# The gate products of a recurrence, taken from high and low parts of both operands

## The diff under test

Both operands of the gate products are split as the large weights are: ScalarE copies the block weights and `xr` into fp32r tiles (`lru_w`, `lru_x`), VectorE subtracts for their low parts, and each of the four products becomes three fp32r matmuls on 256 columns. ScalarE's copy of the weights is at offset 1, its copy of `xr` and both of VectorE's subtractions at offset 2. The gate products now wait for both subtractions. The transfer of the block weights waits for the split of the previous ones instead of the previous gate products.

```diff
+        lru_w = sb("lru_w", [P, 2, 2, 2, P], M0 + 89 * 256, F32R)
+        lru_x = sb("lru_x", [P, 2, 2, T], M0 + 105 * 256 + 64, F32R)
...
                 def gates_():
-                    pe.wait_ge(rg_in, at(32, m, 32))
-                    pe.wait_ge(lru_taps, at(3, m, 3))
+                    pe.wait_ge(lru_w_lo, at(1, m, 1))
+                    pe.wait_ge(lru_x_lo, at(1, m, 1))
...
-                            ins = mm(psM[:, j, b * T:(b + 1) * T], lru["rg"][:, j, b], lru["xr"][:, b], start=True, stop=True)
+                            for w_part, x_part in ((0, 0), (0, 1), (1, 0)):
+                                ins = mm(psM[:, j, b * T:(b + 1) * T], lru_w[:, j, b, w_part], lru_x[:, b, x_part],
+                                         start=w_part + x_part == 0, stop=w_part == 1)
...
+            def gate_weights_hi(kind, m):
+                act.wait_ge(rg_in, at(32, m, 32))
+                for j in range(2):
+                    ins = nc.scalar.activation(lru_w[:, j, :, 0], L["rg"][:, j], ACT.Copy)
+                ins.then_inc(lru_w_hi, 1)
+
+            def gate_input_hi(kind, m):
+                act.wait_ge(lru_taps, at(3, m, 3))
+                nc.scalar.activation(lru_x[:, :, 0], L["xr"][:], ACT.Copy).then_inc(lru_x_hi, 1)
...
-                        "lru": {0: [conv0_], 3: [gelu_square], 5: [gate_tanh], 7: [exps, gelu_tanh], 9: [lru_root], 10: [lru_hi]},
+                        "lru": {0: [conv0_], 1: [gate_weights_hi], 2: [gate_input_hi], 3: [gelu_square], 5: [gate_tanh], 7: [exps, gelu_tanh], 9: [lru_root], 10: [lru_hi]},
...
+            def gate_weights_lo(kind, m):
+                dve.wait_ge(lru_w_hi, at(1, m, 1))
+                for j in range(2):
+                    ins = V.tensor_tensor(lru_w[:, j, :, 1], L["rg"][:, j], f32(lru_w[:, j, :, 0]), ALU.subtract)
+                ins.then_inc(lru_w_lo, 1)
+
+            def gate_input_lo(kind, m):
+                dve.wait_ge(lru_x_hi, at(1, m, 1))
+                V.tensor_tensor(lru_x[:, :, 1], L["xr"][:], f32(lru_x[:, :, 0]), ALU.subtract).then_inc(lru_x_lo, 1)
...
-                        "lru": {1: [taps], 6: [log_a], 8: [decay_sq], 9: [recurrence, gated_y], 10: [lru_lo]},
+                        "lru": {1: [taps], 2: [gate_weights_lo, gate_input_lo], 6: [log_a], 8: [decay_sq], 9: [recurrence, gated_y], 10: [lru_lo]},
...
                 if is_zero(m):
                     pool.wait_ge(pe_units, U0["mq"])
-                wait(pe=side_count("lru", m, "pe", None))
+                else:
+                    pool.wait_ge(lru_w_lo, m)
```

More of the change, by code:

```diff
@@ L284, in hybrid_layer_kernel @@
         lru_conv0, lru_taps = sem("lru_conv0"), sem("lru_taps")
+        lru_w_hi, lru_w_lo, lru_x_hi, lru_x_lo = sem("lru_w_hi"), sem("lru_w_lo"), sem("lru_x_hi"), sem("lru_x_lo")
         gate_ready = sem("gate_ready")
```

## The program it belongs to

```python
def rg_lru(x, w_a, b_a, w_x, b_x, lam):        # x is xr, after the convolution
    b, s, w = x.shape
    xb = x.reshape(b, s, LRU_BLOCKS, LRU_BLOCK_DIM)
    r = jax.nn.sigmoid(jnp.einsum('bsni,nij->bsnj', xb, w_a) + b_a).reshape(b, s, w)
    i_gate = jax.nn.sigmoid(jnp.einsum('bsni,nij->bsnj', xb, w_x) + b_x).reshape(b, s, w)
    log_a = LRU_C * r.astype(jnp.float32) * jax.nn.log_sigmoid(lam.astype(jnp.float32))
    a = jnp.exp(log_a)
    u = jnp.sqrt(-jnp.expm1(2.0 * log_a)) * (i_gate * x).astype(jnp.float32)
    ...
```

## Where the time went without the edit

| | |
|---|---|
| median of three runs | 1623.04 us |
| profiled execution | 1623.35 us, its span 1621.6 us |
| TensorE (PE) busy | 1616.1 us, 100% of the span |
| weight loads (PEld) busy | 1390.7 us, 86% |
| VectorE (DVE) busy | 1052.3 us, 65% |
| ScalarE (ACT) busy | 869.1 us, 54% |
| chain that ended last | PE 97% |
| granted TensorE clock | 9 tenths or more in all 40 slices |
| stretch 231.5 to 256.0 us (an instance) | PE 24.50, DVE 21.07, ACT 17.55 us busy |

### One profiled run, no edit

One profiled execution on the slowest core, in us unless ns is written; L12 is line 12 of the kernel. 1 busy time (PEld: TensorE's weight loads), 2 busy tenths in 40 slices (PEclk: granted clock), 3 DMA queues, 4 the chain that ended last, 5 costly groups with the idle time before them and its releaser, 6 DMA issues.

```text
span 1621.6 us, 24765 instructions
## 1 busy us (share of the span) xinstructions
PE 1616.1 (100%) x8564; PEld 1390.7 (86%) x8564; DVE 1052.3 (65%) x1257; ACT 869.1 (54%) x1192; POOL 25.6 (2%) x30
## 2 busy tenths in 40 slices
PE   9999999999999999999999999999999999999999
PEld 7888888888888888888888888888888888888887
DVE  6865688655656575564755777777777777544443
ACT  6665676466545554555554655555555555433332
POOL 0000121000000000000000000000000000000000
PEclk9999999999999999999999999999999999999999
DMA  8554455655455556555565555655555655565663
GB/s 341 193 194 146 160 171 192 243 191 163 162 184 196 190 181 198 190 190 192 186 196 183 181 182 182 207 190 183 197 181 182 207 191 186 203 203 193 205 207 115
DMA packets 85281, 309.59 MB, mean 191 GB/s; under 512 B 9832, under 2 KB 10352, under 8 KB 84976
## 3 DMA queue, kind: packets, MB, share of 16 engines
q1 hardware_dynamic: 83952, 303.14, 55.7%
q0 software_dynamic: 1136, 5.78, 1.0%
q10 hardware_dynamic: 144, 0.01, 0.0%
HBM read 306.78 MB, written 2.11 MB: 190 GB/s over the span
## 4 chain that ended last, share of the span: by engine, by line
PE 97%; DMA 1%; DVE 1%; SPq 0%; ACT 0%; issue 0%
PE psG L373 94%; PE psM L373 2%; DMA raw<-w_units 1%; DVE W L1035 1%; PE psM L458 0%; PE psM L611 0%; ACT W L676 0%; PE psM L494 0%; PE psM L492 0%; SPq L355 0%; SPq L334 0%; DVE sq_mem L1263 0%; DVE mem_v L1040 0%; DVE sq_mem L1261 0%; DVE sq_x L1258 0%
## 5 line engine op out<-in xcount | busy, mean ns | idle before, releaser
L1035 DVE TENSOR_TENSOR W<-raw,W 128x1024 fp32r<-128x1024 f32 x566 | 688.0, 1228 | 375.4 <-ACT W L676 373.0
L373 PE MATMUL psG<-X,W 128*128 128x512 f32 (+1 forms) x4864 | 845.3, 336 | 0.0
L373 PEld LDWEIGHTS psG<-X,W 128*128 128x128 f32 x4864 | 740.9, 188 | 101.1
L676 ACT ACTIVATE W<-raw 128x1024 fp32r<-128x1024 f32 x566 | 589.8, 1054 | 390.3 <-PE psG L373 373.7
L373 PE MATMUL psG<-W,hidden 128*128 128x512 f32 x1056 | 239.5, 389 | 0.0
L373 PEld LDWEIGHTS psG<-W,hidden 128*128 128x128 f32 x1056 | 198.1, 188 | 41.1
L373 PE MATMUL psG<-W,X 128*128 128x512 f32 x768 | 178.7, 392 | 0.0
L373 PEld LDWEIGHTS psG<-W,X 128*128 128x128 f32 x768 | 143.4, 188 | 29.5
L684 ACT ACTIVATE low<-psG 128x512 f32<-128x512 f32 x100 | 59.7, 597 | 147.5 <-PE psG L373 147.5
L373 PE MATMUL psG<-Y,W 128*128 x768 | 133.1, 335 | 0.0
L373 PEld LDWEIGHTS psG<-Y,W 128*128 128x128 f32 x768 | 116.9, 188 | 15.9
(11 more groups left out here) (191 smaller groups left out, 553.5 us busy)
## 6 DMA issues: line engine op xcount, KB each, us to landing
raw<-w_units SPq DMA_DIRECT2D x566, 512.0 KB, 3.3
xs<-xT SPq DMA_DIRECT2D x4, 512.0 KB, 9.4
x_tok<-x_rows POOLq DMA_DIRECT2D x1, 2048.0 KB, 12.9
mem_raw<-first_data SPq DMA_DIRECT2D x3, 512.0 KB, 5.1
mem_raw<-memT SPq DMA_DIRECT2D x3, 512.0 KB, 7.7
out<-x_tok POOLq DMA_DIRECT2D x3, 512.0 KB, 3.8
lru_rg<-w_rg POOLq DMA_DIRECT2D x8, 128.0 KB, 4.1
c_all<-c_rows POOLq DMA_DIRECT2D x1, 1024.0 KB, 7.2
```

What stands on the lines that cost most here:

```text
L373: return nc.tensor.matmul(*a, skip_group_check=True, **kw)
L676: nc.scalar.activation(slots_of(u)[:, s, :, 0], raw[:, s], ACT.Copy).then_inc(hi_done, 1)
L1035: V.tensor_tensor(slots_of(u)[:, s, :, 1], raw[:, s], f32(slots_of(u)[:, s, :, 0]), ALU.subtract).then_inc(lo_done, 1)
```

## Expected

TensorE was taken to set the time. Three times 1.5 us, less 0.4 us, plus some 0.1 us of signalling each time, gave 4.4 us more and 1627.4 us, with 8 chances in 10 for 1624.6 to 1630.8 us.

## On the chip

Change in run time: +0.2%.

The changed kernel takes 1626.41 us (median of 14 runs, 1626.08 to 1627.04) against 1622.93 us before (14 runs, 1622.48 to 1624.92). The ratio is 1.002, with a 95% interval of 1.0013 to 1.0028: slower by 3.5 us, or 0.21%. The profiled execution took 1626.41 us.

A forecast was written before the change was run, and what follows sets the result against it.

The forecast's parts named there:

- What bounds the kernel: Whole span: TensorE, busy throughout with 97% of the chain that ended last, keeps any gain or loss in the total.
- Who holds it up: VectorE's queue: split and previous low part of Y delay the two subtractions to 234.1 to 234.3 us; TensorE stands about 1.5 us.
- How often: Gate products of four instances: the last three stall; the first, without a previous low part, has time to spare.
- The size of the stall: TensorE before the gate products: 1.5 us per stall, three times, plus some 0.1 us of signalling each time.
- The gain of the products: Gate products on TensorE: twelve matmuls at 0.12 us take 1.44 instead of 1.54 us; 0.4 us gained in all.
- The sum: Whole kernel: three times 1.5 us, less 0.4 us, plus some 0.1 us of signalling each time, gives 4.4 us.
- The rival with slow weight loads: Gate products: weight loads hold each 256-column matmul at 0.19 us, 0.8 us more per instance, near 1630.5 us.
- The rival with an earlier VectorE: VectorE reaches the subtractions over 1 us earlier against TensorE; the products' gain offsets most of the stall: about 1624 us.

## Review

### Why the prediction was right, and which of its terms were off

The main cause of the slowdown is that TensorE stands still in front of the gate products of three of the four instances, 1.55, 1.55 and 1.29 us by the trace, until VectorE has made the low parts. With the products placed one unit later, no product waits and the kernel takes 1623.31 us instead of 1626.41 (1622.78 to 1622.93 before the change). The forecast was 1627.4 us: 1623.04 plus three stalls of 1.6 us, less 0.4 us for cheaper products.

- **What bounds the kernel: right.** TensorE was 97% of the chain that ended last, so each microsecond it lost in the recurrence stayed. Nothing was recovered behind it: from the first unit after the fourth products to the end of the span it is 1363.6 us before and 1363.4 us after, and the 0.2 us between them belongs to the products, as told below.
- **Who holds it up: right.** The prediction said that VectorE comes to the two subtractions only after the split of the unit and the previous instance's low part of Y, about 1.5 us too late. The trace of the changed kernel shows just this order without a gap, ending at 209.28 us, with TensorE starting at 209.53. The rest of VectorE's order was as before: from its last wait to the low part of Y 7.20 us passed before the change (201.18 to 208.38) and 7.21 after it (200.10 to 207.31). With the subtractions moved ahead of the low part of Y each wait was 0.6 us shorter. That these are queues in strict order is also what the Trainium skill says ("PSUM — Partial Sum Buffer", section "Engine vs sequencer instructions": VectorE and ScalarE work first in, first out, and matmuls keep program order). This case agrees: one place in VectorE's order was worth 0.60 us of TensorE's wait.
- **How often: right.** Three instances wait, the first does not: no steps of a previous instance stand in its way, and its subtractions end at 175.92 + 0.69 = 176.6 us, 7.8 us before TensorE gets there. Nor did one wait spare the next: the second was as long as the first, 1.55 us.
- **The size of the stall: a little low.** Three times 1.5 us and 0.1 us of signalling made 4.8 us. No row of the kernel before showed the signalling; after the change TensorE started 0.25, 0.25 and 0.10 us behind the record of the last subtraction. With the old fp32 products and the new waits, TensorE's stretch over the four instances took 5.16 us more than before (78.13 against 72.97 us). A wait costs more than its recorded idle time: the last matmul's record ends 0.16 us after the point where the next would have started (a row 22.24 us long, its successor 22.08 us after its start when nothing waits), and the products behind a wait take 1.46 us to the next unit instead of 1.36.
- **The gain of the products: the term that was mis-sized.** The prediction allowed 0.1 us per instance, 0.4 us in all. With the waits kept in both, the twelve fp32r matmuls were 1.29 us cheaper over the stretch than the four fp32 products. Two things were missed. Twelve take 1.36 us from their first start to the next unit, 0.113 us each, not 0.12. And the fp32 products cost more than the 1.54 us up to the next matmul's start: the record of that next matmul begins while the last fp32 pass has only just begun. The fp32 matmuls of the kernel before (shortest, middle and longest record in ns) and TensorE's timeline there, and below it the timeline of the kernel with the new products one unit later, each from just behind the start of the first unit matmul after the gate products:

```profile
L373 PE MATMUL psM<-lru_xr,lru_rg x32: 378/379/380, 185.0 to 258.0; 128*128 128x256 f32 x32
210.18 0.59 PE L373 MATMUL psM<-lru_xr,lru_rg 128*128 128x256 f32 x2
210.42 0.58 PE L373 MATMUL psG<-X,W 128*128 128x512 f32 x1
```

```profile
211.99 0.39 PE L376 MATMUL psM<-lru_x,lru_w 128*128 128x256 f32 x2
212.22 0.39 PE L376 MATMUL psG<-X,W 128*128 128x512 f32 x1
```

  The eight fp32 records of an instance span 1.89 us and last 0.38 us each, so they start (1.89 - 0.38) / 7 = 0.216 us apart, not 1.54 / 8 = 0.19. The last starts at 210.18 + 0.59 - 0.38 = 210.39 us, the unit's first matmul 0.03 us later, and this one lasts 0.58 us where it lasts 0.39 behind fp32r products. The 128 matmuls of the units between two instances' products bear it out: from their start to the next products 22.27 us pass before (210.42 to 232.69) and 22.08 us with the new products where nothing waits (188.78 to 210.86). So an instance with old products really held 1.54 + 0.19 = 1.73 us, eight times 0.216, and the new ones 1.36: 0.37 us saved, nearly four times the forecast. The 1.29 us are four times 0.18 us and three times 0.19 us, since the stretch ends ahead of the matmul behind the fourth products.
- **The sum: right by two errors that offset.** 4.8 - 0.4 = 4.4 us was forecast; 5.2 - 1.3 = 3.9 us is what the traces show in this stretch, and 3.5 us in the measured times. Outside the stretch, the first matmul behind the fourth products takes off another 0.19 us, and the first instance's products started 0.68 us earlier in the changed kernel's trace than in the one before, after start-up work that the change does not touch (the 0.68 us stand already at 52 us). That leaves 3.0 us, the difference of the two profiled spans (1624.6 and 1621.6 us); the profiled execution of the kernel before was 0.4 us slower than its median. "Slower by over 0.2%", which the forecast gave 0.77, came about only just: 0.21%, with an interval of 0.13 to 0.28%.
- **The rival with slow weight loads: wrong.** It put 0.19 us on each of the twelve matmuls for about 1630.5 us; its own terms make 1630.9, since the 0.4 us gain was left in. A weight load is still recorded at 0.188 us, but the twelve start 0.113 us apart: the loads overlap.
- **The rival with an earlier VectorE: did not come about.** It had VectorE reach the subtractions over 1 us earlier, as ScalarE's new steps shift splits and waits, for about 1624 us. They did shift ScalarE: its copy of the input waits 2.10 us for the taps, and the split of the next unit comes 2.75 us later than before against VectorE's order (7.21 us after the start of that order's first step instead of 4.46). But VectorE turned to that split only at 209.79 us, when it had been ready since 208.36, so VectorE's order stayed as it was.

One thing stood in the rows of before and was not drawn from them, though it does not change the verdict: VectorE had almost no time to spare there before. The split of the unit behind the gate products ended 0.42 us ahead of TensorE's coming to these products. When the products were moved one unit later, so that TensorE came to that unit without them, the split was late in two instances (0.63 and 0.74 us). No run here has the new products with no wait at all; 4 x 0.37 = 1.5 us is what that would gain by the rows above, as an estimate.

### What to carry to other kernels

Before a step is hung on a helper engine that looks 14% idle (VectorE was busy for 21.07 of 24.50 us), follow that engine's order back from the point where the bound engine needs the result: here a gapless chain of recurrence, taps and split left 0.42 us, and behind it came 0.6 us for a step that nothing was waiting for yet and 1.4 us of new work, so that TensorE stood still for 1.55 us. A cheaper product helps only by what its late operands leave of it: here the products gave back 1.5 us in all and the three waits took 5.2. Look for a place where the helper's chain is ahead (here the first instance, by 7.8 us), or put the needed step ahead of what nothing waits for yet (this alone took 0.6 us off each wait). And size a block of matmuls by the distance between two places outside it, since part of its cost can lie in the record of the matmul that follows.

### What the runs showed that was not expected

- Matmuls of 256 columns in fp32 are recorded as two passes that start 0.216 us apart, but the first fp32r matmul behind the last pass is recorded only 0.03 us after it and lasts 0.58 instead of 0.39 us. Counted from start to start, the block looks 0.19 us cheaper than it is.
- Consecutive fp32r matmuls of 256 columns, each with a weight load recorded at 0.188 us, start 0.113 us apart, at a granted clock of 1.00: three of them take 0.34 us, and the fp32 product that they replace 0.43 us.
- A wait of 1.55 us by the record takes about 0.16 us of lost overlap in front and 0.10 us of slower restart with it, 1.8 us in all.
